# Stacked q·k scores over 128 partitions, and probabilities divided on POOL ahead of their transposes

**Profile.** One profiled execution on the slowest core, in us unless ns is written; L12 is line 12 of the kernel. 1 busy time (PEld: TensorE's weight loads), 2 busy tenths in 40 slices (PEclk: granted clock), 3 DMA queues, 4 the chain that ended last, 5 costly groups with the idle time before them and its releaser, 6 DMA issues.

```text
span 3193.8 us, 40425 instructions
## 1 busy us (share of the span) xinstructions
PE 2992.5 (94%) x15384; PEld 2694.3 (84%) x15384; DVE 1580.5 (49%) x2185; ACT 1080.2 (34%) x1792; POOL 341.3 (11%) x371
## 2 busy tenths in 40 slices
PE   5988999899979999995999999899999989999998
PEld 4877889788877777774999999799999989999997
DVE  6765767686655555533343343434343344334343
ACT  4443545354536555543121111321111222121111
POOL 4322111132102222230000000000000000000000
PEclk9999999999987999997999999899999999999999
DMA  4466867765953222214221221321221232121220
GB/s 150 159 214 176 253 202 233 229 194 175 241 181 116 70 70 70 70 60 132 60 66 53 79 66 39 130 78 47 74 66 53 66 118 80 53 67 52 79 66 40
DMA packets 321679, 353.44 MB, mean 111 GB/s; under 512 B 39310, under 2 KB 260622, under 8 KB 321271
## 3 DMA queue, kind: packets, MB, share of 16 engines
q1 hardware_dynamic: 291992, 264.40, 28.7%
q0 software_dynamic: 29568, 87.44, 7.8%
HBM read 266.31 MB, written 85.48 MB: 110 GB/s over the span
## 4 chain that ended last, share of the span: by engine, by line
PE 52%; DMA 1%; DVE 1%; issue 1%; ACT 0%; SPq 0%; POOL 0%; POOLq 0%; ACTq 0%; DVEq 0%
PE ff_acc L83 12%; PE ff_acc L84 12%; PE ff_acc L85 12%; PE ff_down L83 5%; PE ff_down L84 5%; PE ff_down L85 5%; DMA ff_h<-h_dram 0%; DVE ff_xlo L2383 0%; PE ff_down L2272 0%; DMA y<-ff_h 0%; DVE ff_xs L2372 0%; DMA ff_raw<-w_gate_up 0%; ACT ff_xs L2327 0%; ACT ff_xhi L2333 0%; DVE ff_h L2404 0%
## 5 line engine op out<-in xcount | busy, mean ns | idle before, releaser
L83 PE MATMUL ff_acc<-ff_xhi,ff_whi 128*128 128x384 f32 x2112 | 712.0, 337 | 12.0 <-DVE ff_xlo L2383 10.9
L84 PE MATMUL ff_acc<-ff_xlo,ff_whi 128*128 128x384 f32 x2112 | 710.4, 336 | 0.0
L85 PE MATMUL ff_acc<-ff_xhi,ff_wlo 128*128 128x384 f32 x2112 | 710.3, 336 | 0.0
L83 PEld LDWEIGHTS ff_acc<-ff_xhi,ff_whi 128*128 128x128 f32 x2112 | 400.4, 190 | 15.7 <-issue 9.8
L84 PEld LDWEIGHTS ff_acc<-ff_xlo,ff_whi 128*128 128x128 f32 x2112 | 400.4, 190 | 1.2
L85 PEld LDWEIGHTS ff_acc<-ff_xhi,ff_wlo 128*128 128x128 f32 x2112 | 400.0, 189 | 0.0
L2404 DVE TENSOR_TENSOR ff_h<-ff_h,ff_down 128x512 f32<-128x512 f32 x396 | 270.2, 687 | 229.8 <-PE ff_down L85 229.8
L2393 DVE TENSOR_TENSOR ff_prod<-ff_silu,ff_acc 128x384 f32<-128x384 f32 x132 | 73.1, 554 | 600.8 <-ACT ff_silu L2344 600.8
L83 PE MATMUL ff_down<-ff_dhi,ff_ahi 128*128 128x512 f32 x792 | 309.8, 391 | 7.3 <-DVE ff_alo L2396 7.3
L2344 ACT ACTIVATE ff_silu<-ff_acc 128x384 f32<-128x384 f32 x132 | 65.0, 492 | 731.7 <-PE ff_acc L85 731.6
L83 PE MATMUL pr_acc<-pr_xhi,pr_whi 128*128 128x386 f32 (+1 forms) x864 | 304.4, 352 | 6.9 <-DVE pr_xlo L1381 6.9
(11 more groups left out here) (265 smaller groups left out, 4908.3 us busy)
## 6 DMA issues: line engine op xcount, KB each, us to landing
ff_raw<-w_gate_up SPq DMA_DIRECT2D x134, 512.0 KB, 4.9
ff_draw<-w_down SPq DMA_DIRECT2D x33, 1024.0 KB, 4.9
pr_raw<-w_in SPq DMA_DIRECT2D x108, 256.0 KB, 5.5
pr_xs<-x SPq DMA_DIRECT2D x36, 512.0 KB, 4.6
f_dram<-fi_out POOLq DMA_DIRECT2D x32, 512.0 KB, 4.2
fs_a<-f_dram SPq DMA_DIRECT2D x32, 512.0 KB, 6.9
am_h<-x SPq DMA_DIRECT2D x18, 512.0 KB, 3.3
h_dram<-am_h POOLq DMA_DIRECT2D x18, 512.0 KB, 3.0
```

Of the source, the lines that this page charges most:

```text
L83: pe.matmul(out, still[0], moving[0], start=start, stop=False)
L84: pe.matmul(out, still[0], moving[1], start=False, stop=False)
L85: return pe.matmul(out, still[1], moving[0], start=False, stop=stop)
```

**Timings so far.**

| what | before |
|---|---|
| median of three runs | 3199.3 us |
| the profiled execution's own time | 3195.52 us |
| its span | 3193.8 us |
| granted TensorE clock, mean | 0.965 |
| PE busy | 2992.5 us (94%) |
| DVE busy | 1580.5 us (49%) |
| ACT busy | 1080.2 us (34%) |
| POOL busy | 341.3 us (11%) |

**Task.**

```
q = rms_norm(q, q_gain); k = rms_norm(k, k_gain)          # 8 query heads, 2 key heads, 64 wide
s = einsum("bnqhgd,bnkhd->bnhgqk", qb, kb) * 64**-0.5 + bias   # blocks of 128 queries, 384 keys
m = maximum(max(s), sink);  p = exp(s - m)
denom = sum(p) + exp(sink - m)
o = einsum("bnhgqk,bnkhd->bnqhgd", p, vb) / denom
mixed = concat([rms_norm(y_hy, hy_gain), rms_norm(o, at_gain)])
h = x + mixed @ w_out
```

**Modification.**

`qs` holds a block's query halves one above the other: partitions 0 to 63 the high half, 64 to 127 the low half. `kk` holds each key half twice, in both partition halves. One 128-row matmul against the key's high half and one against its low half give the score. The first third of the keys and the first block's queries are loaded during `front`. The buffers of `mixers` are laid out anew; the stage begins without waiting for the last stores, which a new `settled` waits for later. The transposes of the denominators, their ACT copy and POOL's `scale` and `lay_out` are dropped; POOL multiplies a unit's 128x512 probabilities by the reciprocals (`level`) ahead of that unit's transposes. `denominators` and `sinks` run for each half block. The gate and the transposes of y move from a block's unit 0 to its unit 1.

```diff
@@ tensor
+            still, at = qs[:, n % 2, 2 * (h % 4) + h // 4, :], k0
+            while at < k0 + nk:
+                c, end = at // 6, min(k0 + nk, at // 6 * 6 + 6)
+                out, o = score[:, h % 2, (at - k0) * P:(end - k0) * P], slice((at - 6 * c) * P, (end - 6 * c) * P)
+                pe.matmul(out, still, kk[:, c, 0, h // 4, o], start=True, stop=False)
+                last = pe.matmul(out, still, kk[:, c, 1, h // 4, o], start=False, stop=True)
+                at = end
+            last.then_inc(scored, 1)
-            triple(pe, score[:, h % 2, 0:nk * P], (qhi[rows, n % 2, h % 4, :], qlo[rows, n % 2, h % 4, :]),
-                   (ks2[rows, 0, o], ks2[rows, 1, o]), True, True).then_inc(scored, 1)
         def turn_unit(n, i):
-            if kb == 0:
-                pe.wait_ge(raised, 8 * n + 4 * half + 4)
+            pe.wait_ge(leveled, u + 1)
-        def turn_denominators(n):
...
-                if i == 0 and prepares(n):
+                if i == 1 and prepares(n):
                     turn_y(n - 1)
...
@@ gpsimd
-        def lay_out(n):
...
-        def scale(n):
...
+        def level(n, i):
+            nk = keys(n)[1]
+            half, kb = i // nk, i % nk
+            u = unit_base(n) + i
+            if kb == 0:
+                pool.wait_ge(inverted, 2 * n + half + 1)
+            part = prob[:, half_index(n, 4 * half) % 3, :, kb * P:(kb + 1) * P]
+            rd = stat[:, n % 2, 5, 4 * half:4 * half + 4].rearrange("p (j o) -> p j o", o=1)
+            pool.tensor_tensor(part, part, rd.to_broadcast([P, 4, P]), ALU.mult).then_inc(leveled, 1)
+            pool.wait_ge(leveled, u + 1)
...
+        level(0, 0)
         for n in range(NB + 2):
             for i in range(units(n)):
                 if prepares(n):
-                    if i == 1:
-                        scale(n - 1)
                     if i == 2:
                         hyena_low(n - 1)
                     if i == late_unit(n):
                         attention_low(n - 1)
-                if n < NB and i == late_unit(n):
-                    lay_out(n)
+                after = (n, i + 1) if i + 1 < units(n) else (n + 1, 0)
+                if after[0] < NB:
+                    level(*after)
...
@@ vector
-                if n < NB and i == late_unit(n):
-                    denominators(n)
+                if n < NB and i == 1:
+                    denominators(n, 1)
+                if i == units(n) - 1 and n + 1 < NB:
+                    denominators(n + 1, 0)
```

More of the change, by code:

```diff
@@ L306, in front @@
     eps = pr.sb("eps", [P, 1])
+    cx_at = pr.end
     cx = pr.sb("cx", [P, 2, 2, CH + 2])
@@ L373, in front @@
     itab = ir.sb("table", [P, 2, 2, 2, P], F32R)
+    rows_at = ir.end
     rows = ir.sb("rows", [P, 2, HY])
@@ L376, in front @@
     bias_end = ir.end
-    br = Place(nc, "br", fs.end)
+    kept_on = Place(nc, "am", qp.end)
+    early_q = kept_on.sb("q", [P, HEADS, P])
+    early_k = kept_on.sb("kk", [P, 3, 2, 2, T // 3], F32R)
+    br = Place(nc, "br", qe.end - 4 * 2 * 2 * CH - 16928)
     brow = br.sb("table", [33, HEADS])
@@ L426, in front @@
         y.sem(n) for n in ("masked", "hot_in", "row_sum", "row_copied", "row_out", "fallen_in", "flipped", "bias_out"))
-    handed_on = y.sem("handed_on")
+    handed_on, q_first, k_first = y.sem("handed_on"), y.sem("q_first"), y.dma_sem("k_first")
     free_again = f.own + [*us_in, u_high, u_low, u_spectral, uo_re, uo_im]
@@ L548, in store @@
                 sp.wait_ge(k_low, 2 * g + c + 1)
-                sp.dma_start(k2_dram[:, :, to:to + CH], kvst[:].bitcast(F32)).then_inc(kv_stored, 16)
+                sp.dma_start(k2_dram[:, :, to:to + CH].rearrange("b p c -> p b c"), kvst[:].bitcast(F32)).then_inc(kv_stored, 16)
         def store_rows(m):
@@ L664, in z_step @@
             if t == 4:
+                for d in range(2):
+                    sp.wait_ge(q_out[d], 16 * 4)
+                for d in range(2):
+                    sp.dma_start(early_q[64 * d:64 * d + 64], qk_dram.rearrange("k (a p) c -> p (k a) c", a=2)[:, :, 0:P]).then_inc(q_first, 16)
                 sp.wait_ge(row_out, 16)
@@ L842, in z_step @@
                 pool.nop().then_inc(handed_on, 1)
+            if t == 6:
+                pool.wait_ge(kv_stored, 16 * 4)
+                for d in range(2):
+                    pool.dma_start(early_k[64 * d:64 * d + 64, 0].rearrange("p b g c -> p (b g) c"), k2_dram.rearrange("b (g p) c -> p (b g) c", g=2)[:, :, 0:T // 3]).then_inc(k_first, 16)
         y_samples = y_rows[0:LS].rearrange("(a b) c -> b a c", b=N2)
@@ L1578, in finished @@
         engine.wait_ge(inverse_done, N2)
+        engine.wait_ge(rows_copied, N2)
         engine.wait_ge(hyena_out, 2 * NU + 2 * CT * NG)
@@ L1581, in finished, with settled @@
         engine.wait_ge(bias_out, HEADS)
+        engine.wait_ge(v_low, 2 * NG)
+    def settled(engine):
         engine.wait_ge(kv_stored, 16 * 4 * NG)
@@ L1587, in finished, with mixers @@
                 engine.wait_ge(x0_out[s][c], 16 * x0_stores(ROUNDS - 1, CT, c))
-    return r.own + f.own + y.own, free_again, (sync, gpsimd, tensor, scalar, vector), finished, bias, bias_end
-def mixers(nc, ctx, spare, finished, sink, w_hy, w_at, hy_gain, at_gain, ident_in, qk_dram, k2_dram, v2_dram, y_rows, x0_dram, x, h_dram, bias, low, high):
+    zones = SB0, cx_at, pr.end, rows_at, bias_end, kept_on.end
+    carried = ident, bias, early_q, early_k, q_first, k_first, zones
+    return r.own + f.own + y.own, free_again, (sync, gpsimd, tensor, scalar, vector), carried, finished, settled
+def mixers(nc, ctx, spare, carried, finished, settled, sink, w_hy, w_at, hy_gain, at_gain, qk_dram, k2_dram, v2_dram, y_rows, x0_dram, x, h_dram):
     NS = LS // P
@@ L1644, in mixers @@
     r = Room(nc, ctx, "am", spare)
[L1645 to L1670, removed]
+    ident, bias, q, kk, q_first, k_first, zones = carried
+    z1, z2, z3, z4, z5, z6 = (Place(nc, "am", at) for at in zones)
+    whi, wlo = z1.sb("whi", [P, KT, D], F32R), z1.sb("wlo", [P, KT, D], F32R)
+    prob = z1.sb("prob", [P, 3, 4, CH])
+    qs = z1.sb("qs", [P, 2, HEADS, P], F32R)
+    phi, plo = z1.sb("phi", [P, 2, 4 * P], F32R), z1.sb("plo", [P, 2, 4 * P], F32R)
+    raw = hx = z2.sb("raw", [P, 2, D])
+    x0 = z2.sb("x0", [P, 2, CT, P])
+    yhi, ylo = z3.sb("yhi", [P, 2, KT, P], F32R), z3.sb("ylo", [P, 2, KT, P], F32R)
+    ao = z3.sb("ao", [P, 2, 4, P])
+    yp = z3.sb("yp", [P, CT, P])
+    sq2 = z3.sb("sq2", [P, 2, 2, P])
+    sq = z4.sb("sq", [P, KT, P])
+    vs2 = z5.sb("vs2", [P, 2, 6, P], F32R)
+    yr = z5.sb("yr", [P, 2, HY])
+    stat = z6.sb("stat", [P, 2, 6, HEADS])
+    sk = z6.sb("sk", [P, HEADS])
+    nsk = z6.sb("nsk", [P, HEADS])
+    gain = z6.sb("gain", [P, KT])
+    norms = z6.sb("norms", [P, 2, 4])
+    ones = z6.sb("ones", [P, 2])
     score = r.ps("score", [P, 2, 512])
@@ L1676, in mixers @@
     consts, gains_in, set_up, w_in, w_high, w_low = r.sem("consts"), r.sem("gains_in"), r.sem("set_up"), r.sems("w_in", 2), r.sem("w_high"), r.sem("w_low")
-    k_in, v_in, q_in, q_high, q_low = r.sems("k_in", 3), r.sems("v_in", 3), r.sems("q_in", 2), r.sem("q_high"), r.sem("q_low")
+    k_in, v_in, q_in, q_high, q_low = r.sems("k_in", 2), r.sems("v_in", 3), r.sem("q_in"), r.sem("q_high"), r.sem("q_low")
     scored, biased, negated, shifted = (r.sem(n) for n in ("scored", "biased", "negated", "shifted"))
@@ L1680, in mixers @@
     turned, p_high, p_low, weighted, outed = (r.sem(n) for n in ("turned", "p_high", "p_low", "weighted", "outed"))
-    laid_out, rd_turned, rd_copied, scaled = (r.sem(n) for n in ("laid_out", "rd_turned", "rd_copied", "scaled"))
+    leveled = r.sem("leveled")
     y_in, x0_in, y_turned, gated = r.sems("y_in", 2), r.sems("x0_in", 2), r.sem("y_turned"), r.sem("gated")
@@ L1685, in mixers @@
     h_in, mixed, added, stored = r.sems("h_in", 2), r.sem("mixed"), r.sem("added"), r.dma_sems("stored", 2)
-    def tokens_of(c):
-        return slice(c * NTT // 3, (c + 1) * NTT // 3)
+    q_heads = qk_dram.rearrange("k (a p) c -> p (k a) c", a=2)
+    k_parts = k2_dram.rearrange("b (g p) c -> p (b g) c", g=2)
     def sync(sp):
@@ L1693, in bring_q @@
         def bring_q(n):
-            if n >= 2:
-                sp.wait_ge(q_low, n - 1)
-            sp.dma_start(q[:, n % 2], qk_dram[0:4, :, n * P:(n + 1) * P].rearrange("k p c -> p k c")).then_inc(q_in[n % 2], 16)
+            sp.wait_ge(q_low, n)
+            for d in range(2):
+                sp.dma_start(q[64 * d:64 * d + 64], q_heads[:, :, n * P:(n + 1) * P]).then_inc(q_in, 16)
         def bring_w(k):
@@ L1713, in bring_h @@
                 sp.wait_ge(stored[t % 2], 16 * (t // 2))
+            else:
+                sp.wait_ge(w_low, KT - 1 + t)
             sp.dma_start(hx[:, t % 2, :], x[t]).then_inc(h_in[t % 2], 16)
-        bring_q(0)
         sp.dma_start(sk[:], sink.partition_broadcast(P)).then_inc(consts, 16)
-        sp.dma_start(ident[:], ident_in).then_inc(consts, 16)
         bring_q(1)
+        settled(sp)
```

(121 more changed lines are left out.)

4 lines of the change are left out of this document (removed).

**Predicted.** The prediction took PE to bound the mixers' stage. From 3199 us it took off about 50 us of gains and added 80 us of stalls behind POOL, giving about 3230 us, range 3178 to 3285.

**Outcome.** Run time went up by 3.0%.

The change made the kernel slower: 3294.8 us (median of four runs, 3287.66 to 3298.56) against 3198.0 us for the kernel before in the same session, a ratio of 1.030 with a 95% interval of 1.028 to 1.032. The forecast was 3230 us, and its range ended at 3285.

What follows compares the result with a forecast made beforehand.

Steps and rivals of the forecast that it cites:

- The direction: Whole kernel: the change makes it slower by over 0.2%, chance 0.66; faster by over 0.2%, chance 0.28.
- The stalls in a block: Mixers' stage: PE waits for POOL's divisions about 2.8 us at unit 4, 1.4 at unit 3, 1.4 at unit 0.
- part of the stalls would overlap: Mixers' stage: stalls of some 90 us over 16 blocks partly overlap, so 80 us are counted.
- sum of -50 and +80 us: Whole kernel: gains of about 50 us against 80 us of PE's stalls behind POOL.
- The third score pass: Scores in the mixers' stage: dropping the third pass saves 0.17 us a head, 24 us for 144 heads.
- the denominators' transposes: Mixers' stage: dropping four transposes (0.6 us a block) and the 0.56 us ACT-copy wait saves up to 20 us.
- The way in: Start of the mixers' stage: early queries and keys cut about 10 us of PE's 13.96 us wait for the first score.
- Its strongest other way: Mixers' stage: stalls mostly hidden, 2 us a block remain, gains stand whole, about 3182 us; no chance of its own given.

**Why the prediction was wrong.**

The direction was right, the time was not: 3230 us was forecast, 3178 to 3285 as the range, and 3294.8 us was measured.

**The main cause.** A unit is four heads' probabilities for 128 keys, and a block of 128 queries has up to six, numbered from 0. A unit's transposes on PE now wait for a division that POOL, in order, takes up behind its other work. With the divisions left out the kernel took 3138.0 us, so where they stand they cost 157 us, of which the rest of the change wins back 60. With the same divisions put ahead of POOL's other work in each unit it took 3218.4 us: 76 of the 157 us are the order of POOL's queue. Of the other 81 (88 between the two profiled executions) the traces show 40 us as idle time of PE in the stage, most of it the wait ahead of unit 0 (2.2 to 2.3 us in a block), and 33 us as lost to half clock; 12 lie ahead of the first output-projection matmul.

**The stalls in a block, forecast at 2.8, 1.4 and 1.4 us.** The forecast had unit 4 wait behind the attention's low half and its sum, unit 3 behind the Hyena's low half, and unit 0 behind the reciprocal. The mechanism and two sizes were right: 2.77 us ahead of unit 4, 1.30 ahead of unit 3. That the first fits so well is partly luck: the division took 1.04 us, not the 1.3 that the forecast gave it, and PE came that much sooner (1.0 us behind the low half's start, not 1.2). Ahead of unit 0 it was 2.32 us, since that division lasts 2.01 us, not 1.04, while DVE subtracts two SBUF tiles. The Trainium skill ("GPSIMD Engine Reference", section "Specifications") says that the SBUF interfaces are shared with VectorE, with contention when its instruction has two SBUF inputs; the trace agrees: 2.01 us beside a subtraction of 1.22 us, 1.04 us without one. The forecast took off 10 us because part of the stalls would overlap. They did not: PE was idle for 99 us of the stage, against 8 before. It also counted 16 blocks with all three stalls, while 14 of the 18 have six units; the shorter blocks wait too.

**The clock, which the forecast left out. This is the step that failed.** The forecast's sum of -50 and +80 us took every pass at the durations of the kernel before, whose stage ran at a clock of 0.99. At 16 of the 17 waits of 2.5 to 2.9 us, and at 5 of the 14 of 2.2 to 2.3, the clock fell to 1.2 GHz for 3 to 7 us, and the mean over the stage is 0.92. Beside the same PE work undisturbed (369.3 us) and the 99 us of waits, 41 us of the 509.8 remain, and the half-rate stretches account for 36 of them: PE worked in them for 72 us. The other 5 us are not explained. With PE filled with idle transposes in the same waits the clock was 0.99 and the kernel took 3268.8 us, 26 us less than with the change alone, though the fillers and what was left of the waits together lasted 5 us longer than the waits had. That alone is more than the 10 us by which the measured time lies above the range. The Trainium skill ("TensorE: Matmul & The Clock Gate", section "HAM oscillation — how this bites in real kernels") describes a kernel whose every tile starts throttled because a wait comes back in each; the trace agrees: the clock falls in nearly every block, once or twice.

**The third score pass, forecast at 24 us, and the denominators' transposes, up to 20 us.** Too small together. Without the division PE's time from the first to the last output-projection matmul fell from 431.6 to 369.3 us, by 62 us, and an ordinary block from 26.6 to 22.1 us, by 4.5. A pass of 128 rows is worth 0.17 us by a run that put one back, which is the forecast's price. But the old passes had 64 rows and stood between matmuls of 128 rows, and a run in which the extra pass had 64 rows instead of 128 took 54 us more (3218.8 against 3164.8 us), 0.39 us for each pass of an ordinary block. This cost of changing the number of rows is what the forecast's term lacked. In the kernel before, a group of three such passes between two of 128 rows takes 0.56 us more than the two passes now; 0.17 of it is the pass and 0.39 the changes of row number. Eight passes (1.4 us), six groups' changes (2.3 us) and the denominators (0.44 us of transposes and the wait of 0.56) make 4.7 us a block against 4.5 measured. Four blocks, where keys from two thirds double the number of passes, give 0.8 to 0.9 us of it back each, and the shorter blocks and the last two steps of the stage save less.

**The way in, forecast to gain 10 us.** It lost 3 us at the first score and 19 us at the first output-projection matmul. The forecast took the shorter wait as a gain and put what the early loads do to the stage before at nothing. The wait for the first score fell from 14 to 5 us, but that stage ended at 943 us, not 931, and with the loads put back behind it at 934. With late loads the kernel took 3297.6 us, the same within its spread. From the first score to the first output-projection matmul it is 53 us before, 69 with the change and 58 with the change but no division. So 11 us of the other 16 belong to the divisions in the first blocks, and 5 to the rest of the change; apart from the divisions the trace shows one new wait of size there, for the second block's queries: 7.5 us with the divisions and 14.3 without.

**The account.** PE's work -62, waits +99, clock +41 (36 by the half-rate stretches, the rest unexplained), way in and first blocks +19: +97 us up to the last output-projection matmul. The forecast had some -40 for PE's work, -10 for the way in and +80 for the waits. Its strongest other way, stalls mostly hidden, did not happen.

**What to carry to other kernels.**

When the bounding engine comes to wait for work on another engine, price that engine's queue: where it stands in program order, behind what, and what the other engine does at that moment. Moving one call ahead of two others gave back 76 us here. And where the forecast is that TensorE will wait for some microseconds in each round, add some microseconds of its work at half rate after the longer waits; the busy times of a kernel that hardly waited don't hold that cost.

**What the runs showed of the hardware.**

- A 64-row matmul among 128-row ones is dearer than one with all 128 rows: 0.39 us more for each isolated pass of 384 columns, at 2.4 GHz. The Trainium skill ("TensorE: Matmul & The Clock Gate", section "Why this matters for your kernels") says that a single matmul of 32 rows takes the same time as one of 128. Where the row number changes from one matmul to the next, the measurement here differs, and it decides.
- The clock fell to 1.2 GHz at 16 of 17 waits of 2.5 to 2.9 us and at 5 of 14 waits of 2.2 to 2.3 us; with the divisions put first, at 11 of 13 waits of 2.2 to 2.3 us, and also at one of 2.1 and one of 1.1 us. So the length of a wait alone did not decide it. With 14 transposes in the wait, and 0.7 to 1.3 us of it left, the clock stayed.
- A POOL multiplication of 128x512 float32 took 1.04 us, and 2.01 us beside a DVE subtraction of 1.22 us with two SBUF operands. It went the other way too: a DVE operation of 128x4 with two SBUF operands took 0.16 us, and 1.00 to 1.02 us in the 12 of 36 cases in which such a multiplication ran nearly all the time beside it.
